# Two blocks of gate logits computed ahead of attention by seven quarter products, with fewer gate products in attention and sample attention

### What does this kernel compute?

```python
def token_mixer(h, l, p, h0_re, h0_im, bufs):
    proj = h @ p['w_in'][l]                       # u (512), then q, k, v (768 each)
    y, hr, hi = s5_scan(u, ...)                   # state space branch
    y = jax.nn.gelu(y).astype(h.dtype)
    y = y * jax.nn.sigmoid(y @ p['w_glu'][l])
    ssm_branch = y @ p['w_br_ssm'][l]
    ...                                           # attention of three groups, prompt and samples
    attn = jnp.sum(wgt[..., None] * jnp.stack(outs, axis=0), axis=0).reshape(n, t, ATTN_OUT_WIDTH)
    attn_branch = attn.astype(h.dtype) @ p['w_br_attn'][l]
    gates = jax.nn.sigmoid(h @ p['w_mgate'][l] + p['b_mgate'][l])     # 1024 -> 2048
    g_ssm, g_attn = jnp.split(gates, 2, axis=-1)
    merged = g_ssm * ssm_branch + g_attn * attn_branch
    return merged @ p['w_out'][l], hr, hi, new_kv
```

### What does the change do?

Gate blocks 0 and 1 (`m`, 12 of the 48 gate units) are appended to the six q and k blocks and made by the same seven quarter products, with the bias added as the quarters are put together; GpSimd stores the quarters to the scratch tensor. Attention then holds pieces of `u` alone, three per tile instead of two. Sample attention holds 18 gate units instead of 24: one less in each of the three `turn_probs`, one less in `merge`, two less in `merged`. The 18 late units stay. The ring's slots and the order of loads are planned anew.

```diff
+EARLY_GATES = 2
 ...
+        gate_blk = [("m", b) for b in range(EARLY_GATES)]
 ...
+        for n, blk in enumerate(gate_blk + ada_blk[20:24]):
+            slot_of[blk] = 2 + n % 2
+        slot_of.update({("v", 0): 0, ("v", 1): 1, ("v", 2): 0})
+        load_order = order + gate_blk + [in_blk[6], in_blk[7], ada_blk[20], ada_blk[21], in_blk[8], ada_blk[22], ada_blk[23]]
+        order += gate_blk + [in_blk[6], ada_blk[20], ada_blk[21], in_blk[7], ada_blk[22], ada_blk[23], in_blk[8]]
 ...
         QK = in_blk[:6]
+        STR = QK + gate_blk
+        def ada_in(g, name):
+            return [(g, name)] if g < len(QK) else []
         products = []
-        for g in range(len(QK)):
-            products += [(g, "P1"), (g, "rows")] + ([(g - 1, "P4"), (g - 1, "ada1"), (g - 1, "P3")] if g else [])
-            products += [(g, p) for p in ("P5", "P6", "P2", "P7", "ada0")]
-        products += [(len(QK) - 1, p) for p in ("P4", "ada1", "P3")]
+        for g in range(len(STR)):
+            products += [(g, "P1"), (g, "rows")] + ([(g - 1, "P4")] + ada_in(g - 1, "ada1") + [(g - 1, "P3")] if g else [])
+            products += [(g, p) for p in ("P5", "P6", "P2", "P7")] + ada_in(g, "ada0")
+        products += [(len(STR) - 1, "P4")] + ada_in(len(STR) - 1, "ada1") + [(len(STR) - 1, "P3")]
 ...
+U_PIECES = ((0, 3), (3, 6), (6, KT))
 ...
+                    for g in range(len(QK), len(STR)):
+                        b = STR[g][1]
+                        for i, j, taken_by, n in ((0, 0, s_pa, 3 * g + 3), (1, 1, s_pd, 5 * g + 3), (1, 0, s_pd, 5 * g + 4), (0, 1, s_pd, 5 * g + 5)):
+                            pool.wait_ge(taken_by, n)
+                            pool.dma_start(scratch["gates"][2 * b + i, :, HALF * j:HALF * (j + 1)], quarter(g, i, j)).then_inc(s_gq, 16)
 ...
                     for i in range(NU + 2):
                         if i < NU:
                             scores(i)
-                        if i < U_STEPS:
-                            if i >= 1:
-                                u_step(i)
-                        elif i < NU:
-                            gate_unit(i - U_STEPS)
+                        if i >= 1:
+                            u_step(i)
 ...
-        FILL = {"start": 1, "params": 1, "c_h0": 1, "merge": 5, "merged": 4}
+        FILL = {"start": 1, "params": 1, "c_h0": 1, "merge": 4, "merged": 2}
         for g in range(GROUPS):
-            FILL.update({f"scores{g}": 1, f"turn_probs{g}": 2, f"values{g}": 1, f"next{g}": 0})
+            FILL.update({f"scores{g}": 1, f"turn_probs{g}": 1, f"values{g}": 1, f"next{g}": 0})
```

More of the change, by code:

```diff
@@ L132, in build, with landed, slot_before @@
         in_blk = [("q", b) for b in range(3)] + [("k", b) for b in range(3)] + [("v", b) for b in range(3)]
+        gate_blk = [("m", b) for b in range(EARLY_GATES)]
         order = ada_blk[:8]
[L134 to L138, removed]
+        for n, b in enumerate(in_blk[:6]):
+            order += [b] + ada_blk[8 + 2 * n:10 + 2 * n]
+        slot_of = {blk: n % RING for n, blk in enumerate(order)}
+        for n, blk in enumerate(gate_blk + ada_blk[20:24]):
[3 more added lines that the diff above has]
+        order += gate_blk + [in_blk[6], ada_blk[20], ada_blk[21], in_blk[7], ada_blk[22], ada_blk[23], in_blk[8]]
+        loads_of_slot = [[blk for blk in load_order if slot_of[blk] == i] for i in range(RING)]
+        def landed(blk):
+            return 16 * (loads_of_slot[slot_of[blk]].index(blk) + 1)
+        def slot_before(blk):
+            n = loads_of_slot[slot_of[blk]].index(blk)
+            return loads_of_slot[slot_of[blk]][n - 1] if n else None
         IN_COL = {"u": 0, "q": SSM_W, "k": SSM_W + 768, "v": SSM_W + 1536}
-        U_AT = [max(n for n in range(len(order)) if n % RING == 2 + w) for w in range(2)]
+        U_AFTER = [loads_of_slot[2 + w][-1] for w in range(2)]
+        U_LANDED = [landed(blk) + 16 for blk in U_AFTER]
         SQ = WB // 4
@@ L152, in block_src @@
         def block_src(kind, b):
-            w, c = (w_ada, b * WB) if kind == "ada" else (w_in, IN_COL[kind] + b * WB)
+            w, c = {"ada": (w_ada, b * WB), "m": (I["w_mgate"][0], b * WB)}.get(kind) or (w_in, IN_COL[kind] + b * WB)
             return w[:, c:c + WB].rearrange("(k p) c -> p k c", p=P)
@@ L251, in quarter, with gate_bias, quarter_free, unit_bank @@
             def quarter(g, i, j):
-                dst = q_t if QK[g][0] == "q" else k_t
-                return dst[:, 2 * QK[g][1] + i, HALF * j:HALF * (j + 1)]
+                kind, b = STR[g]
+                if kind == "m":
+                    if (i, j) == (1, 0) and b % 2:
+                        return v_mem[:, 0:HALF]
+                    return mask_mem[:, HALF * (2 * i + j):HALF * (2 * i + j + 1)]
+                dst = q_t if kind == "q" else k_t
+                return dst[:, 2 * b + i, HALF * j:HALF * (j + 1)]
+            def gate_bias(g, i):
+                n = 64 + 2 * STR[g][1] + i
+                return prm_t[:, n:n + 1]
+            def quarter_free(eng, g, i, j):
+                if STR[g][0] == "m":
+                    blocks = STR[g][1] - ((i, j) == (1, 0))
+                    if blocks > 0:
+                        eng.wait_ge(s_gq, 64 * blocks)
             def sample_rows(g):
-                rows = q_srow if QK[g][0] == "q" else k_srow
-                return rows[:, WB * QK[g][1]:WB * (QK[g][1] + 1)]
+                kind, b = STR[g]
+                rows = {"q": q_srow, "k": k_srow, "m": krow[0:NS].rearrange("p i c -> p (i c)")}[kind]
+                return rows[:, WB * b:WB * (b + 1)]
             def bank_of(g, x):
                 return bank[3 * (g % 2) + x]
+            def unit_bank(e):
+                return bank[e % NB if e < FIRST_V else (e + 3 * (len(STR) % 2)) % NB]
+            turned_rows = bank_of(len(STR) - 2, 0)
             u_flat1 = u_rows[:, :, :, :].rearrange("p g j c -> p (g j c)")
@@ L280, in _ @@
                     sp.dma_start(xr[0:NS, TT, :], I["x_sample"].rearrange("b t d -> (b t) d")).then_inc(s_xrow[1], 16)
-                    for n, blk in enumerate(order):
-                        if n >= RING:
-                            old = order[n - RING]
+                    for n, blk in enumerate(load_order):
+                        old = slot_before(blk)
+                        if old is not None:
                             if old[0] == "ada":
                                 sp.wait_ge(s_ada, old[1] + 1)
-                            elif old in QK:
-                                sp.wait_ge(s_pr, nth[QK.index(old), "P3"])
+                            elif old in STR:
+                                sp.wait_ge(s_pr, nth[STR.index(old), "P3"])
                             else:
@@ L293, in _ @@
                             continue
-                        sp.dma_start(ring[:, n % RING, :].rearrange("p (k c) -> p k c", k=KT),
-                                     block_src(*blk)).then_inc(s_w[n % RING], 16)
+                        sp.dma_start(w_of(blk), block_src(*blk)).then_inc(s_w[slot_of[blk]], 16)
                     for w in range(2):
-                        kind, b = order[U_AT[w]]
-                        assert kind == "ada" and U_AT[w] % RING == 2 + w
+                        kind, b = U_AFTER[w]
+                        assert kind == "ada"
                         sp.wait_ge(s_ada, b + 1)
@@ L350, in _, with ada @@
                     pe.wait_ge(s_cv, 2)
-                    def ada(n, b):
-                        pe.wait_ge(s_w[n % RING], 16 * (n // RING + 1))
-                        w = ring[:, n % RING, :].rearrange("p (k c) -> p k c", k=KT)
+                    def ada(b):
+                        loaded(pe, ("ada", b))
+                        w = w_of(("ada", b))
                         pe.wait_ge(s_ac, b - 1 if paired(b) and b > 8 else b)
@@ L489, in turn_sample_rows @@
                     def turn_sample_rows():
[L490 to L493, removed]
+                        pe.wait_ge(s_pa, 3 * len(STR) - 1)
+                        for g in range(len(STR)):
+                            for i in range(2):
+                                c = 2 * g + i
+                                m = nc.tensor.transpose(turned_rows[:, NS * c:NS * (c + 1)], sample_rows(g)[:, i * P:(i + 1) * P], ident[0:NS, 0:NS])
                         m.then_inc(s_adt, 1)
                     for g, name in products:
-                        if (g, name) == (len(QK) - 1, "P4"):
+                        if (g, name) == (len(STR) - 1, "P4"):
                             turn_sample_rows()
@@ L511, in _ @@
                         if kind == "ada":
-                            ada(n, b)
+                            ada(b)
                             continue
-                        pe.wait_ge(s_w[n % RING], 16 * (n // RING + 1))
-                        w = ring[:, n % RING, :].rearrange("p (k c) -> p k c", k=KT)
+                        loaded(pe, order[n])
+                        w = w_of(order[n])
```

(83 more changed lines are left out.)

124 lines of the change are left out of this document (52 added, 72 removed).

### What does the profiler show before the change?

How to read it: one execution, slowest core, us unless ns; L and a number is a source line. 1 busy time by engine, 2 the same in 40 slices (tenths; PEclk the granted TensorE clock), 3 DMA queues, 4 the chain that set the end, 5 groups by cost and what they waited for, 6 DMA issues and landing times. The chain is left out here.

```text
span 1392.7 us, 21248 instructions
## 1 busy us (share of the span) xinstructions
PE 1333.9 (96%) x8719; PEld 795.1 (57%) x8719; DVE 614.5 (44%) x1304; ACT 324.1 (23%) x692; POOL 128.6 (9%) x157
## 2 busy tenths in 40 slices
PE   4899999999999999999999999999999999999997
PEld 3344448876667666666567666788873433333333
DVE  6743352325343145870392234343675532222258
ACT  4200002545544210122322122111221111101113
POOL 0000001024000042010000000000001111111110
PEclk9999999999999999999999999999989999999999
DMA  9424323329002362422412174530057899999775
GB/s 365 130 91 155 125 91 131 124 70 346 23 18 72 82 213 79 149 69 75 86 62 96 47 248 141 183 128 31 31 197 266 345 415 405 411 404 408 311 294 235
DMA packets 123987, 248.98 MB, mean 179 GB/s; under 512 B 24331, under 2 KB 88475, under 8 KB 114649
## 3 DMA queue, kind: packets, MB, share of 16 engines
q1 hardware_dynamic: 100768, 200.34, 40.2%
q0 software_dynamic: 11600, 30.54, 5.9%
q10 hardware_dynamic: 11522, 16.73, 3.4%
HBM read 208.30 MB, written 46.24 MB: 183 GB/s over the span
## 5 line engine op out<-in xcount | busy, mean ns | idle before, releaser
L2440 PE MATMUL psum<-ring,big 128*128 128x256 f32 x512 | 116.7, 386 | 0.0
L1317 PE MATMUL psum<-h_t,ring 128*128 128x352 f32 x368 | 111.4, 461 | 1.1 <-ACT gate_units L1608 1.1
L2589 PE MATMUL psum<-w_gate_up,u_rows 128*32 128x512 f32 x608 | 107.8, 597 | 2.3 <-ACT u_rows L2756 1.4
L2440 PEld LDWEIGHTS psum<-ring,big 128*128 128x128 f32 x512 | 97.9, 194 | 13.7 <-issue 0.4
L2589 PE MATMUL psum<-ring,u_rows 128*32 128x512 f32 x576 | 99.1, 594 | 0.7 <-ACT u_rows L2756 0.7
L1317 PEld LDWEIGHTS psum<-h_t,ring 128*128 128x128 f32 x368 | 69.0, 190 | 38.3 <-issue 1.6
L2612 PE MATMUL psum<-big 128*32 128x512 f32 x736 | 86.3, 610 | 0.0
L474 PE MATMUL psum<-big,u_rows 128*128 128x512 f32 x144 | 63.9, 593 | 0.0
L2109 PE MATMUL psum<-big,h_t 128*128 128x352 f32 x192 | 60.5, 459 | 1.9 <-PEq L2062 1.9
L2766 ACT ACTIVATE big<-psum 128x256 f32<-128x256 f32 x23 | 8.8, 383 | 226.9 <-PE psum L2589 226.9
L2589 PE MATMUL psum<-big,u_rows 128*32 128x512 f32 x288 | 58.2, 613 | 1.8 <-DMA w_gate_up<-in_w_exp_up 1.8
(11 more groups left out here) (560 smaller groups left out, 2175.0 us busy)
## 6 DMA issues: line engine op xcount, KB each, us to landing
big<-in_w_exp_down SPq DMA_DIRECT2D x32, 1024.0 KB, 10.5
ring<-in_w_ada SPq DMA_DIRECT2D x24, 1024.0 KB, 7.8
w_gate_up<-in_w_exp_gate SPq DMA_DIRECT2D x13, 1024.0 KB
w_gate_up<-in_w_exp_up SPq DMA_DIRECT2D x13, 1024.0 KB
ring<-in_w_exp_gate SPq DMA_DIRECT2D x13, 1024.0 KB, 5.2
ring<-in_w_exp_up SPq DMA_DIRECT2D x13, 1024.0 KB, 8.0
ring<-in_w_in SPq DMA_DIRECT2D x11, 1024.0 KB, 10.1
h_t<-tmp_gates SPq DMA_DIRECT2D x48, 176.0 KB, 2.6
```

Source lines behind the costliest of these rows:

```text
L1317: m = T_.matmul(bank[4 + u % 4][:, 0:CW], w_[:, k, c0:c0 + P], ht3[:, k, j * CW:(j + 1) * CW], start=(k == 0), stop=(k == KT - 1))
L2440: m = T_.matmul(bank[2 * (i % 2) + b // 2][0:r, (b % 2) * WB:(b % 2 + 1) * WB], merged_t[:, k, t * P:t * P + r], w[:, k, :], start=(k == 0 ...
L2589: m = T_.matmul(bank[i][at, :], x_t[i][:, k * P + CHUNK * c:k * P + CHUNK * (c + 1)], w_gu[use_of(e, GSLOTS)[0]][:, :, k, :], start=(k == ...
```

### How long did it take before?

| what | value |
| --- | --- |
| time, median of three | 1387.12 us (1384.86 to 1392.66) |
| profiled execution: time, and its span in the page | 1392.66 us, 1392.7 us |
| TensorE (PE) busy | 1333.9 us, 96% of the span |
| VectorE (DVE) busy | 614.5 us, 44% |
| ScalarE (ACT) busy | 324.1 us, 23% |
| DMA traffic | 248.98 MB, mean 179 GB/s |

### What was predicted before the run?

TensorE was taken to bound the front and attention, a VectorE chain part of sample attention. 51.3 us added, less 28.5 and 12 us, gave +11 us, plus 1 us for small waits: 1399 us, range 1391 to 1406 us.

### What happened to the run time?

The kernel now needs 0.86% more time.

The kernel with the change takes 1402.78 us (median of six, 1398.83 to 1407.07), the kernel before 1387.36 us (median of six, 1384.86 to 1392.66). The ratio is 1.0086, with a 95% interval of 1.0067 to 1.0106. So the change is slower, by 11.9 us going by the ratio (9.3 to 14.7) and by 15.4 us going by the medians.

The account below looks back on a forecast made before the run.

Parts of the forecast that it names:

- wait some 16 us: End of sample attention: with four gate units less, TensorE is done some 16 us before the merge and waits.
- The sum: Whole kernel: 51.3 - 28.5 - 12 = +11 us, and 1 us added for small waits, so 1399 us.
- Front: Ahead of attention: two gate blocks of seven products added, about 25.6 us each, 51.3 us together, no wait expected.
- Attention: Attention: six units of about 4.8 us removed, 29 us, of which 28.5 us were taken as given back.
- Sample attention: Sample attention: six units removed, 29 us of TensorE work, but only about 12 us of time given back.
- 2.3 us of slack: Behind the last sample scores: merge ends at 614.05, TensorE's units at about 616.4; only 2.3 us can be had.
- small waits at the new seams: Where the changed parts meet: 1 us added to the sum for small waits.
- The chain: Behind the last sample scores (557.8 us): VectorE builds tables and merges without a pause, from 597.77 to 614.05 for the merge.
- The other side: Sample attention: VectorE's chain starts earlier or shortens as much as TensorE, full 58 us return, about 1381 us; over 0.5% faster: 0.06.

### Why was the prediction right, and where its reasoning fell short?

**The main cause.** The change is slower because it adds 52.0 us of TensorE work in front and gets only about 40 us of it back behind: 31.0 us in attention, where TensorE was the limit, and 10.3 us in sample attention, less 1.7 us at the border between the two. Sample attention lost 29 us of TensorE work as well, but four of its six removed units stood over the way from the last sample scores to the merge of the three groups on VectorE, and that way kept its length: 40.25 us from these scores to the beginning of the merge before, 40.34 us after. Up to the turning of the merged rows TensorE took 58.8 us before and 56.7 us after, and it now stands still for 15.90 us until the merge is done; the prediction had said that it would wait some 16 us. Three unneeded gate units put into this wait (14.36 us of products) made the kernel no slower (ratio to the kernel before 1.0067, against 1.0086). With all six units computed once more where they had stood, their result unused, it was 7.6 us slower than the change (about 1 to 14 us by the intervals) and not 29 us.

**The sum.** The prediction came to +12 us. The ledger of the two traces has +12.4 us at the turning of the merged rows, and the whole times lie 11.9 us apart by the ratio. That it fits so closely is in part luck: attention gave 2.5 us more than was forecast, and front, sample attention and border together cost 3.1 us more.

**Front: predicted 51.3 us, measured 52.0 us.** A gate block was priced as a q or k block, 27.66 us, less two small products of about 1.0 us (`ada`) that stand between its quarter products and that a gate block lacks. That carried over: the second gate block began 26.56 us after the first, which still had one such product of the block ahead of it. TensorE's rows show no wait at the new loads.

**Attention: predicted 28.5 us back, measured 31.0 us.** Six units of about 4.8 us were taken out, a little less than their 29 us was forecast, and five small waits of TensorE among and right behind these units, 2.6 us together, went too; the steps that now hold pieces of `u` alone show no gap. (The 31.0 us are counted from the first v unit.) With only this half of the change (one gate block early, sample attention untouched) the kernel took 1386.05 us against 1389.35 us, a ratio of 0.9976 (0.9956 to 0.9995): seven products in place of six direct units do pay where TensorE is the limit.

**Sample attention: predicted 12 us back, measured 10.3 us without the border.** The units where the softmax rows of the first two groups are turned (`turn_probs`) were to give 9.5 us, as if their whole length counted; 8.3 us came, and TensorE then waited 1.72 us for VectorE ahead of the second group's values, which it had not done before. Of the four units behind the last scores 2.06 us came, where 2.3 us of slack had been read from the trace, as the time between the end of the merge and the end of TensorE's units. This step carried the forecast: the worth of a unit was read from the end of the merge, not from the unit's length.

**The border: not in the sum as a term of its own, 1.7 us.** TensorE's wait between the last unit of attention and the next one grew from 1.06 to 2.72 us. The load of a weight block now stands ahead of the last store of attention rows, and the stage ends when the stores are done; that this is the reason is read from the order of the issues and not tested. The forecast had 1 us for small waits at the new seams. The trace of the change even flatters the border: in five of the six other kernels that were run with it, the gate unit behind the wait took 6.5 to 6.7 us instead of 4.97 us, at a lower granted clock, so that some 3.3 us would be the usual price (an estimate from these rows).

**The lower clock: missed, 2.8 us.** After the 15.90 us without work the granted clock is 0.50, the 1.2 GHz level, and the way from the turning of the merged rows to the first taps takes 12.57 us instead of 9.73 us; with the wait filled by unneeded products it was 1.00 in the same stretch and 9.80 us. The Trainium skill, page "TensorE: Matmul & The Clock Gate", section "What's actually happening", says that a clock gate follows how busy the array has been recently and passes half of the pulses when it has been idle; this trace agrees with its 0.50 behind the wait. The forecast has no term for it. In the whole times these 2.8 us are not seen: the intervals are too wide, and the two traces differ by more in stages that the change leaves alone.

**The chain: half of it seen.** The prediction said that VectorE's tables and merge alone make the chain behind the last scores. With the last 16.3 us of the table left out, the merge began only 2.4 us earlier, counted from these scores, because VectorE then waited 13.86 us for the attention rows to come back from memory. With the table as it was and the load of these rows issued 19 us earlier nothing moved (ratio to the kernel before 1.0085, interval 1.0053 to 1.0117). With the rows loaded early and the last part of the table taken from VectorE and given to GpSimd, the merge began 11.6 us earlier. So two chains, table and load, end within about 2 us of each other and the merge needs both. The number was right because it was read from where the merge ended, whichever chain held it. Whether the 15.90 us can be won back by shortening both stays open: in the one try, with the table on GpSimd, the merge lasted 12.9 us longer (29.12 instead of 16.26 us) and TensorE still waited 15.05 us.

**The other side.** The prediction's way to a faster kernel was a return of all 58 us (1381 us), which would have needed the way to the merge to shrink with the products over it. It stayed at 40.3 us.

### What carries over to other kernels?

Products that stand over another engine's chain are worth what the chain leaves, not their length: read from the trace by how much the products end later than the chain, and take no more than that slack as gain. Before moving such products elsewhere at a full price, compare that price with the slack; here 52 us were paid in front for 31 us of real savings in attention and some 10 us in sample attention, while the half that replaced only products on the limiting engine won 3.3 us. And when a wait has one cause in the profile, look for a second one that ends just before it.

### What did the runs show of the hardware that was not expected?

The lower clock stays for a while behind a wait: in the change the granted clock is still 1.00 when the products end at 612.8 us, 0.97 from 614 to 616 us, 0.50 (the 1.2 GHz level) from 616 us to 638 us, though the array works again from 628.69 us, on transposes with small waits between them, and 1.00 from 641 us. It also falls without one: a late gate unit at 660.74 us, with no idle time ahead, took 6.43 us instead of 5.00 us, at a granted clock of 0.57 from 660 to 664 us. And the same short wait does not always cost: the gate unit behind the border of attention and sample attention took 4.97 us after 2.72 us of idle time in the change and after 2.34 us in the run with the six units computed again, but 6.5 to 6.7 us in the five other experiments, after 2.51 to 3.15 us.

VectorE slowed down beside GpSimd more than expected: with GpSimd building its table beside the merge, VectorE's add of 1280 elements took 3.07 us instead of 1.49 us, its product of 3072 elements 4.94 us instead of 3.36 us, and its sum of 1024 elements 3.25 us instead of 1.22 us. The Trainium skill, page "SBUF — State Buffer", section "Who interferes with whom", says that a VectorE instruction with two inputs in SBUF contends with a GpSimd instruction that reads SBUF; these rows agree, all of them operations of two inputs. They look like turns taken, in this one trace and as far as GpSimd's spans can be trusted: VectorE's add began at 615.97 us while a product of GpSimd ran (614.56 to 617.69 us) and ended at 619.04 us, 1.35 us behind that product, which is nearly its usual 1.49 us. In the same way the product of 3072 elements ended 3.22 us behind the GpSimd instruction that had begun before it, and the sum of 1024 elements 1.09 us behind. It goes the other way too: two GpSimd products of 16 elements took 4.43 us beside VectorE's product of 3840 elements, which kept its 4.16 us.
